# State of an mLSTM's first half: tokens times weighted keys, then times the value weights, in place of that half's values

## The diff under test

The first half's values are no longer computed. Their share of the state, the sum over tokens of weighted key times value, is taken as (tokens times weighted keys) times the value weights: eight units of kind a, 4 steps each, give a matrix of 1024 x 512 (`a_mat`), and `first_pe` multiplies it by the columns of vm0 and vm1 before these are split. vm0 and vm1 keep four tiles each; the keys' sum over tokens, once the ones column of the values, is a matmul of its own (`sums_pe`). v0 goes ahead of qm, vm0 and vm1, the gate rows are cut in three parts, the four tiles of raw tokens are loaded a second time, and the memory's steps stand between the value units.

```diff
-IN_PIECES = [("km", CKM), ("vm0", CVM), ("vm1", CVM + CW), ("qm", CQM)]
-for _x, _g in (("v", 0), ("k", 0), ("v", 1), ("k", 1), ("k", 2), ("q", 0), ("v", 2), ("q", 1)):
+IN_PIECES = [("km", CKM), ("v0", 2 * AW), ("qm", CQM), ("vm0", CVM), ("vm1", CVM + CW)]
+for _x, _g in (("k", 0), ("v", 1), ("k", 1), ("k", 2), ("q", 0), ("v", 2), ("q", 1)):
...
-SPLIT = [PIECE[name] for name in ("km", "vm0", "vm1", "v0", "k0")]
+SPLIT = [PIECE[name] for name in ("km", "v0", "vm0", "vm1", "k0")]
...
-            tiles = KD if name[1] == "m" else 1 if name[0] == "q" else 5 if name[1] == "0" else 2
-            units += [Unit("n", p, i, KD) for i in range(tiles)] + [Unit("s", p, 0, KD)]
+            tiles = range(4, 8) if name[:2] == "vm" else range(
+                KD if name == "km" else 1 if name[0] == "q" else 5 if name[1] == "0" else 2)
+            units += [Unit("n", p, i, KD) for i in tiles] + [Unit("s", p, 0, KD)]
+            if name == "v0":
+                units += [Unit("a", PRE, k, 4) for k in range(KD)]
...
+                if u == self.first["v0"] + 3:
+                    self.turn_pre_pe()
         return last
+
+    def pe_pre(self, u):
+
+        pe, s, unit = self.nc.tensor, self.s, self.units[u]
+        half = unit.i % 2
+        pe.wait_ge(s["xl_set"], self.turns[u, half])
+        for m in range(4):
+            if unit.i == 0:
+                pe.wait_ge(s["kwl_set"], m + 1)
+            x_hi, x_lo, out = self.x_hi[0][:, half, m, :], self.x_lo[0][:, half, m, :], self.ps[:, u % 2, 0:CW]
+            pe.matmul(out, x_hi, self.kw_hi[:, m, :], start=(m == 0), stop=False)
+            pe.matmul(out, x_hi, self.kw_lo[:, m, :], start=False, stop=False)
+            last = pe.matmul(out, x_lo, self.kw_hi[:, m, :], start=False, stop=(m == 3))
+        return last
+
+    def turn_pre_pe(self):
+
+        pe, h8 = self.nc.tensor, slice(0, H)
+        pe.wait_ge(self.s["g_pre"], 1)
+        for m in range(4):
+            last = pe.transpose(self.ps[:, 6, m * H:(m + 1) * H], self.rows_z[h8, m * P:m * P + P],
+                                self.c("ident", h8)[:, 0:H])
+        last.then_inc(self.s["g_trp"], 1)
+
+    def turn_pre_act(self):
+
+        act = self.nc.scalar
+        act.wait_ge(self.s["g_trp"], 1)
+        act.activation(self.wexp[:, 0:4].rearrange("p m h -> p (m h)"), self.ps[:, 6, 0:4 * H], ACT.Exp).then_inc(
+            self.s["g_trpd"], 1)
+
+    def weigh_pre(self, eng, m):
+
+        eng.wait_ge(self.s["g_trpd"], 1)
+        km = self.km_pre[:, m, :].rearrange("p (h c) -> p h c", h=H)
+        eng.tensor_tensor(km, km, bc(self.wexp[:, m, :], [P, H, DH]), ALU.mult).then_inc(
+            self.s["kwp_set" if eng is self.nc.gpsimd else "kwd_set"], 1)
+
+    def kept_act(self, i):
+
+        act, s = self.nc.scalar, self.s
+        for m in (2 * i, 2 * i + 1):
+            act.wait_ge(s[("kwp_set", "kwd_set")[i]], m % 2 + 1)
+            act.activation(self.kw_hi[:, m, :], self.km_pre[:, m, :], ACT.Copy).then_inc(s["kwh_set"], 1)
+
+    def kept_dve(self, i):
+
+        dve, s = self.nc.vector, self.s
+        if i == 0:
+            for m in (2, 3):
+                self.weigh_pre(dve, m)
+        for m in (2 * i, 2 * i + 1):
+            dve.wait_ge(s["kwh_set"], m + 1)
+            dve.tensor_tensor(self.kw_lo[:, m, :], self.km_pre[:, m, :], self.kw_hi[:, m, :].bitcast(F32),
+                              ALU.subtract).then_inc(s["kwl_set"], 1)
+
+    def sums_pe(self, i):
+
+        pe, s = self.nc.tensor, self.s
+        pe.wait_ge(s["kt_done"], 4)
+        for j in range(4):
+            out = self.ps[:, (4 if j < 3 else 5), (j % 3) * E + DV:(j % 3) * E + DV + 1]
+            for m in range(4):
+                last = pe.matmul(out, self.km_pre[:, m, j * P:(j + 1) * P], self.root_col[:, m:m + 1], start=(m == 0),
+                                 stop=(m == 3))
+        last.then_inc(s["n_pre"], 1)
+
+    def first_pe(self, i):
+
+        pe, p = self.nc.tensor, PIECE[f"vm{i}"]
+        self.wait(pe, self.units[self.first["vm0"] - 5].free)
+        self.pe_weights(p, 0)
+        self.pe_weights(p, 1)
+        for h in range(4 * i, 4 * i + 4):
+            for k in range(KD):
+                w = self.slot(p, k // 4)[:, (k % 4) * CW + (h % 4) * DV:][:, 0:DV]
+                last = pe.matmul(self.state_at(0, h)[:, 0:DV], self.a_mat[:, k, h * DH:(h + 1) * DH], w, start=(k == 0),
+                                 stop=(k == KD - 1))
+        last.then_inc(self.s["s_pre"], 1)
...
+        if q in (2, 3):
+            eng.wait_ge(self.s["s_pre"], q - 1)
...
+        if unit.kind == "a":
+            return self.xt[:, :, unit.i * P:(unit.i + 1) * P]
...
+            if v == self.first["v0"] + 4:
+                self.weigh_pre(self.nc.gpsimd, half)
...
+            if u == self.first["v0"] + 1:
+                self.logs_act(1)
+            if v == self.first["v0"] + 4:
+                self.turn_pre_act()
...
+        elif unit.kind == "a":
+            dst, scale = self.a_mat[:, i, :], self.par("g1")[:, i:i + 1]
...
+            if i < 4:
+                scale = self.rs_two[:, i:i + 1]
...
+        v0, qm, vm0, vm1, k0, v1 = (first[name] for name in ("v0", "qm", "vm0", "vm1", "k0", "v1"))
+        pre = v0 + 6
+        at[km + 7] += [("gates", 0)]
+        at[v0] += [("logs", 0), ("spread", 0)]
+        at[v0 + 3] += [("later", 0), ("kept", 0), ("pre", 0), ("kept", 1), ("pre", 1)]
+        for i in range(KD - 2):
+            at[pre + i] += [("pre", i + 2)]
+        at[v0 + 5] += [("later", 1)]
+        for i, u in enumerate((pre + 5, pre + 5, pre + 6, pre + 6)):
+            at[u] += [("keys", i)]
+        at[pre + 3] += [("split", 0)]
+        at[pre + 5] += [("split", 1)]
+        at[qm] += [("gates", 1), ("sums", 0), ("gates", 2)]
+        at[qm + 1] += [("first", 0), ("gates", 3), ("split", 2)]
+        at[qm + 2] += [("gates", 4)]
+        at[qm + 3] += [("gates", 5)]
+        at[vm0] += [("decay", 0)]
+        for i, u in enumerate((qm + 1, qm + 1, qm + 2, qm + 3)):
+            at[u] += [("weigh", 4 + i)]
...
+        at[vm0 + 2] += [("mem", 0), ("first", 1), ("state", 0)]
+        at[vm0 + 3] += [("mem", 2)]
+        at[vm1] += [("mem", 1)]
+        at[vm1 + 1] += [("mem", 3)]
+        at[vm1 + 2].insert(0, ("split", 3))
+        at[vm1 + 3] = [("split", 4), ("split", 5), ("split", 6)] + at[vm1 + 3] + [("mem", 4)]
+        at[vm1 + 4] += [("state", 1)]
+        at[k0] += [("mem", 5)]
+        at[k0 + 1] += [("mem", 6), ("hmt", 0)]
+        at[k0 + 3] += [("mem", 7)]
+        at[k0 + 4] += [("hmt", 1)]
...
+        self.spread_dve(0)
         dve.wait_ge(s["g_ln"], 1)
-        link(dve.tensor_tensor(a[h8, :], z[f8, :], a[f8, :], ALU.subtract))
-
         keep = self.c("keep", h8)
+        link(dve.tensor_tensor(a[h8, pre], z[f8, pre], a[f8, pre], ALU.subtract))
         link(dve.tensor_scalar(z[h8, pre], z[h8, pre], keep[:, 0:1], keep[:, 1:2], ALU.mult, ALU.add))
         link(dve.tensor_scalar(a[h8, pre], a[h8, pre], keep[:, 0:1], None, ALU.mult))
         link(dve.tensor_tensor_scan(b[:, pre], a[h8, pre], self.zero[:], 0.0, ALU.add, ALU.add))
+        link(dve.tensor_tensor(z[h8, pre], z[h8, pre], b[:, pre], ALU.subtract))
+        link(dve.tensor_tensor_scan(m[:, pre], self.zero[:], z[h8, pre], 0.0, ALU.add, ALU.max))
+        dve.tensor_scalar(z[h8, pre], z[h8, pre], m[:, HALF - 1:HALF], None, ALU.subtract).then_inc(s["g_pre"], 1)
...
+        for c in range(4):
+            sp.wait_ge(s["x_sq"], c + 5)
+            sp.dma_start(self.xt[:, c, :], t["xt"][:, c]).then_inc(self.xb_in[c], 16)
```

More of the change, by code:

```diff
@@ L200, in __init__ @@
         for u, unit in enumerate(self.units):
-            self.first.setdefault(NAMES[unit.piece], u)
+            self.first.setdefault(unit.name, u)
         self.plan_units()
@@ L220, in __init__ @@
         self.xt_in = [sem(f"xt_in{i}") for i in range(TILES)]
+        self.xb_in = [sem(f"xb_in{i}") for i in range(4)]
         self.dve = Chain(nc.vector, sem("dve_c"))
@@ L280, in plan_units @@
         self.split = [u for u, unit in enumerate(self.units) if unit.kind == "n" and unit.piece in SPLIT]
-        self.kq = [u for u, unit in enumerate(self.units) if unit.kind == "n" and NAMES[unit.piece][0] in "kq"
-                   and NAMES[unit.piece] != "km"]
+        self.turns = {}
+        for u, unit in enumerate(self.units):
+            for half in (0, 1) if u in self.split else (unit.i % 2,) if unit.kind == "a" else ():
+                self.turns[u, half] = len(self.turns) + 1
+        self.kq = [u for u, unit in enumerate(self.units) if unit.kind == "n" and unit.name[0] in "kq"
+                   and unit.name != "km"]
     def kq_info(self, w):
         unit = self.units[self.kq[w]]
-        name = NAMES[unit.piece]
+        name = unit.name
         g = int(name[1])
@@ L294, in turned @@
     def turned(self, u):
-        name, last = NAMES[self.units[u].piece], self.units[u + 1].kind == "s"
+        name, last = self.units[u].name, self.units[u + 1].kind == "s"
```

(143 more changed lines are left out.)

122 lines of the change are left out of this document (73 added, 49 removed).

## What the kernel has to compute

```python
    h = _rmsnorm(x, norm1_g)
    z = jnp.einsum('btd,de->bte', h, w_in)
...
    b = jnp.cumsum(lf, axis=1)
...
    num = dec[..., None] * jnp.einsum('bthd,bhde->bthe', q, C) + jnp.einsum('btsh,bshe->bthe', wqk, v)
    den = dec * jnp.einsum('bthd,bhd->bth', q, n) + jnp.sum(wqk, axis=2)
    h = num / jnp.maximum(jnp.abs(den), jnp.exp(-m_t))[..., None]
...
    ws = jnp.exp(b[:, -1:, :] - b + ig - m_new[:, None, :])
    C_new = dstate[..., None, None] * C + jnp.einsum('bsh,bshd,bshe->bhde', ws, k, v)
    n_new = dstate[..., None] * n + jnp.einsum('bsh,bshd->bhd', ws, k)
```

## Where the time went without the edit

| what | value |
|---|---|
| median of three runs | 608.27 us |
| the profiled execution's own time | 607.59 us |
| span of its slowest core (core 2) | 605.8 us |
| spans of all cores | 603.4 to 605.8 us |
| TensorE busy | 580.8 us (96%) |
| VectorE busy | 281.8 us (47%) |
| ScalarE busy | 182.4 us (30%) |
| GpSimd busy | 144.0 us (24%) |
| granted clock of the cores | 0.994 to 0.997 |
| moved by DMA | 112.83 MB, mean 186 GB/s |

### Its profile

The page is one execution under the profiler, slowest core; times in us unless marked ns, Lnnn a source line. Parts: engine busy times, 40 slices in busy tenths (PEclk is TensorE's granted clock), DMA queues, the critical chain, the costliest instruction groups (busy, mean ns, idle before and its releaser), DMA issues.

```text
span 605.8 us, 9521 instructions; the slowest of 8 cores (603.4 to 605.8 us)
## 1 busy us (share of the span) xinstructions
PE 580.8 (96%) x3968; PEld 485.0 (80%) x3968; DVE 281.8 (47%) x516; ACT 182.4 (30%) x368; POOL 144.0 (24%) x109
## 2 busy tenths in 40 slices
PE   1899999989999999999999999999999999999998
PEld 1788887868879787885445477988889999999998
DVE  2479567980206548489289753234543230000000
ACT  3444654352333337432121111224540220000000
POOL 3434555565572848330000000000000000000000
PEclk9999999989999999999999999999999999999999
DMA  8976293089309714007469557557249998766860
GB/s 231 329 230 196 76 236 70 1 208 144 66 14 265 165 63 156 1 1 264 157 202 307 182 213 256 187 195 270 85 156 316 334 343 308 283 248 212 268 198 13
DMA packets 20714, 112.83 MB, mean 186 GB/s; under 512 B 2832, under 2 KB 5776, under 8 KB 11408
## 3 DMA queue, kind: packets, MB, share of 16 engines
q1 hardware_dynamic: 20672, 112.24, 61.1%
HBM read 109.58 MB, written 13.64 MB: 203 GB/s over the span
## 4 chain that ended last, share of the span: by engine, by line
PE 74%; DVE 13%; POOL 4%; DMA 3%; issue 2%; ACT 2%; SPq 0%; POOLq 0%; ACTq 0%; DVEq 0%
PE ps L391 39%; PE ps L409 8%; PE ps L411 7%; PE ps L410 7%; DMA w<-i_w_pieces 3%; DVE acc L1468 3%; POOL w_lo L468 2%; DVE sc L1217 2%; POOL x_lo L492 2%; PE ps L1202 1%; PE ps L1278 1%; PE ps L1033 1%; POOL ww L1042 1%; PE ps L1246 1%; DVE own L920 1%
## 5 line engine op out<-in xcount | busy, mean ns | idle before, releaser
L409 PE MATMUL ps<-w_hi,x_hi 128*128 128x512 f32 x272 | 112.3, 413 | 18.3 <-DVE w_lo L468 13.5
L492 POOL TENSOR_TENSOR x_lo<-xa,x_hi 128x512 fp32r<-128x512 f32 x68 | 94.8, 1396 | 114.1 <-ACT x_hi L486 114.1
L410 PE MATMUL ps<-w_lo,x_hi 128*128 128x512 f32 x272 | 108.4, 399 | 0.0
L411 PE MATMUL ps<-w_hi,x_lo 128*128 128x512 f32 x272 | 108.3, 398 | 0.0
L486 ACT ACTIVATE x_hi<-xa 128x512 fp32r<-128x512 f32 x68 | 42.7, 631 | 128.1 <-PE ps L411 93.3
L409 PEld LDWEIGHTS ps<-w_hi,x_hi 128*128 128x128 f32 x272 | 51.7, 190 | 32.2 <-issue 16.4
L411 PEld LDWEIGHTS ps<-w_hi,x_lo 128*128 128x128 f32 x272 | 52.0, 191 | 12.6
L410 PEld LDWEIGHTS ps<-w_lo,x_hi 128*128 128x128 f32 x272 | 52.2, 192 | 10.4
L391 PE MATMUL ps<-w,xr 128*128 128x512 f32 x136 | 60.4, 595 | 0.0
L1468 DVE SCALAR_TENSOR_TENSOR acc<-w,xs,acc 128x512 f32<-128x512 f32 x67 | 55.9, 834 | 3.7 <-DMA w<-i_w_pieces 1.1
L391 PEld LDWEIGHTS ps<-w,xr 128*128 128x128 f32 x136 | 25.3, 190 | 29.4 <-issue 29.2
(11 more groups left out here) (285 smaller groups left out, 841.4 us busy)
## 6 DMA issues: line engine op xcount, KB each, us to landing
w<-i_w_pieces SPq DMA_DIRECT2D x45, 1024.0 KB, 8.2
w_last<-i_w_pieces SPq DMA_DIRECT2D x9, 1024.0 KB, 8.9
kmt<-i_w_pieces SPq DMA_DIRECT2D x8, 1024.0 KB, 10.0
w_late<-i_w_pieces SPq DMA_DIRECT2D x8, 1024.0 KB, 9.3
w<-i_w_down SPq DMA_DIRECT2D x7, 704.0 KB, 6.6
xa<-i_xa SPq DMA_DIRECT2D x8, 512.0 KB, 15.4
xt<-i_xt SPq DMA_DIRECT2D x8, 512.0 KB, 14.5
w_late<-i_w_down SPq DMA_DIRECT2D x4, 704.0 KB, 7.1
```

The costliest lines, as they stand in the source:

```text
L409: pe.matmul(out, x_hi, w_hi, start=(k == 0), stop=False)
L410: pe.matmul(out, x_hi, w_lo, start=False, stop=False)
L411: last = pe.matmul(out, x_lo, w_hi, start=False, stop=(k == KD - 1))
L492: pool.tensor_tensor(self.x_lo[q][:, half], self.x_part(v, half), self.x_hi[q][:, half].bitcast(F32), ALU.subtract).then_inc(s["xl_set"], 1)
```

## On the chip

New time over old: 0.994, so faster.

The changed kernel is a little faster: its ratio to the kernel before is 0.994, 95% interval 0.9923 to 0.9956, so about 604.7 us of 608.36 (0.994 x 608.36), a gain of 3.7 us. The two executions behind the ratio took 604.31 and 605.57 us; two others, in which some cores had a lower granted clock than the rest of the chip, are left out. The span of the profiled execution's slowest core went from 605.8 to 602.5 us.

The account below looks back on a forecast made before the run. TensorE, busy nearly without a gap, was taken to set the time. Removing 50.9 us and adding 36.1 us saves 14.8 us; with 3 us of waits against some 2 us idle before, it predicted 595 us, from 590 to 602.

Parts of the forecast that it names:

- the sum of TensorE's work: Over the changed stages on TensorE: 50.9 us removed less 36.1 us added, a balance of 14.8 us.
- the keys' sums: Added on TensorE: 16 products of one column, 32 records at the pace of 64 in 7.8 us, 3.9 us.
- the products with the value weights: Added on TensorE: 64 products, 9 us if the pace of 32 in 4.5 us holds, up to 15 otherwise.
- The removed work: On TensorE: eight tiles of vm0 and vm1 at 5.8 us, 46.4 us, plus the first half's state, 4.5 us.
- The eight new units: Added on TensorE: 12 products each at the same shape, half a tile each, 8 x 2.9 = 23.2 us.
- The waits: TensorE waiting for operands: 3 us allowed in all, against some 2 us idle in the second stretch before.
- The loop of the new units: Unit of 2.9 us against GpSimd's 1.39 us lo half, behind ScalarE's eviction and hi half: about level with TensorE.
- the weighted keys' lo parts: On VectorE they queue behind gate rows; their wait is part of the 3 us allowed in all.
- The strongest way to a slower kernel: VectorE delivers the keys' weights late, TensorE stands some 18 us, about 611 us; slower was given 0.06.

## Afterwards

### Why the prediction was wrong

The forecast was 595 us, between 590 and 602, from 14.8 us less work on TensorE and about 1 us more waiting; the change gave 604.7 us. The direction was right, the size was not.

**Main cause: TensorE's clock.** The step that failed is the sum of TensorE's work: it took every added product at the pace that such products have at the full clock, and put what they do to the clock at nothing. In the changed kernel the keys' sums, 16 products of one column, are 32 records that keep TensorE busy for 5.0 us. While they run the granted clock falls to 0.50, 1.2 GHz, and on the profiled core it comes back at about 150 us: a broadcast of the gates takes 2.0 us instead of 1.1, a unit of qm 3.7 instead of 2.0. With the same 16 products streaming 128 equal columns instead of one, the clock stayed at 1.00 on six of eight cores and at 0.81 or more on the other two, and from the start of the sums to the end of the first half of the products with the value weights it took 12.8 us instead of 17.5. So 4.7 us of the gain were lost to this one fall on six of the cores, and 3.1 us on the two where it was shorter. It is the largest single loss. The forecast priced the sums at 3.9 us, which is right at the full clock (3.8 us on a core where the clock fell only at their end), and asked only how long they take, not what they do to the work behind them. The kernel before showed that the clock can fall: from 120 to 140 us its mean on the slowest core was 0.91, as it went to 0.50 behind a wait of 1.0 us.

The Trainium skill, page "TensorE: Matmul & The Clock Gate", section "Part 1: The HAM clock gate", has the array at 1.2 GHz unless recent activity releases it to 2.4 GHz. The trace agrees on the two levels, with granted 0.50 and 1.00; here the clock fell while the profile showed TensorE busy.

**The removed work was sized well.** Eight tiles at 5.8 us, 46.4 us: TensorE's split products from km's end to k0's took 150.8 us before (624 records) and 106.1 us after (432), 44.7 us less (the times from each record's start to the next, idle time taken off, on the slowest core of each). Both have a part at half clock; with half of that part taken off, an estimate, they are 149.3 and 103.0 us, 46.3 less. The eight new units, tokens times weighted keys, were put at 23.2 us and took 23.1.

**The products with the value weights were sized low.** The sum used 9 us, the pace of the state products that they replace, with 15 as the other bound. In the changed kernel the first half, partly at half clock, took 6.7 us and the second, at the full clock, 6.0; with the sums widened the first half took 6.0 as well. So 64 such products cost 12.0 us at the full clock, 3.0 over the term, though their form, a stationary operand of 64 columns and 128 columns streamed, is that of the old ones but for one column. What sets their pace was not tried.

**The waits fell elsewhere than forecast, and they cost twice.** The forecast allowed 3 us for them in all. The loop of the new units, a hi half on ScalarE and a lo half on GpSimd for each, kept up but for its start. There TensorE waited 2.5 us on the profiled core for the weighted keys' lo parts, behind the own half's gate rows on VectorE, as was feared (on the other cores about 2 us, the larger part for an eviction on ScalarE), and on three cores the clock fell to 0.50 behind it. With these rows put behind the keys it waited 1.4 us, and the clock stayed. Not foreseen: GpSimd weighs the own half's four keys, 4.7 us, ahead of the lo part of vm0's next tokens, TensorE stands for 2.9 us, and on seven of eight cores the clock falls to 0.50 once more behind it. With the weighings put later the wait fell to 0.3 us on one core and 1.3 on another, and no core went to half clock there.

**The strongest way to a slower kernel**, VectorE handing over the first half's weights some 18 us late, did not come: the wait on that path was 2.5 us at most.

**The balance.** The changed units lie in one stretch, which took 196.6 us before and 194.3 us after (medians of the eight cores). If half of the time that TensorE worked at 0.50 is counted as lost, which is an estimate, the 196.6 us are 192.0 of work at the full clock, 2.9 of waits and 1.7 lost to the clock; the 194.3 us are 181.4, 5.6 and 7.4. The forecast meant 13.8 us less (14.8 less 1) and 2.3 came, so 11.5 are missing. Of these 5.7 are the clock. Another 4.2 are work, which fell by 10.6 instead of 14.8, with 3.0 of them the products with the value weights. The last 1.7 are waits, which grew by 2.7 instead of 1 (rounding leaves 0.1 too much).

With the sums widened, the weighings later and the gate rows behind the keys, all three together, the ratio to the kernel before was 0.9785, which is 595.2 us at 608.3 us for the kernel before. That this is the forecast's number is in part luck: over 4 us less work was saved than the sum has, but the 1.7 us that the kernel before loses to the clock went too, which the sum hasn't. On another chip, on the four cores that kept the full clock in that stretch with the three edits, the change took 606.7 us and the three edits 596.9 (medians of the profiled spans); the stretch took 194.7 and 184.7 us, and the loss to the clock went from 8.2 us to none, the waits from 5.2 to 2.8.

### What to carry to other kernels

A term of a sum is two prices: how long the work takes, and what clock it leaves to the work behind it. Look at the granted clock beside the busy share, since a stretch at 100% busy and clock 0.50 loses as much as one half idle; here 16 one-column products cost up to 4.7 us in this way, and widening them to 128 columns brought that back. When stages are moved or cut short, look again at what stands ahead of the next unit's operands on the helper engines: here 4.7 us of work on GpSimd cost a wait of 2.9 us and a fall of the clock.

### What was not expected of the hardware

A one-column product was no cheaper than one of 128 columns: at the full clock the records of either start 0.112 us apart. The 5.0 us of the one-column sums against 3.8 are the fall of the clock during them, behind which they start 0.213 us apart.

The fall needs no idle time of TensorE: from 120 to 160 us it shows 20.00 of 20 us busy in both stretches, and the clock is 0.50 from 140 to 150 all the same. Behind the wait of 2.9 us the fall comes too, on seven of eight cores, and in the kernel before behind a wait of about 1 us on all eight, so the traces have both kinds.

The same kernel does not get the same clock everywhere: the kernel before takes 608.4 us in the first measurement and 632.1 and 631.2 us on the two chips of the experiments. On these two some stretches show a third granted level. Two lines of the three edits on the second of them, first core 0, then core 4:

```profile
170.00:180.00 10.00, 9.28 (x50) 7.31 (x50) 8.70 (x7) 6.36 (x17) 8.78 (x7) 0.81 0.56 113
170.00:180.00 10.00, 10.00 (x84) 8.70 (x83) 8.46 (x7) 6.16 (x18) 8.98 (x7) 1.00 0.56 107
```

The 0.81 is neither of the two levels, and cores 0 to 3 have it together there. The Trainium skill, page "TensorE: Matmul & The Clock Gate", section "Seeing it yourself", tells of a peak-current limit that takes a whole die to 13/16 of the clock, 0.8125. The 0.81 agrees. It isn't always the whole die: on the first of the two chips, with the three edits, cores 4 and 5 have 0.81 from 170 to 180 us, while cores 6 and 7 of the same die have 1.00. And the changed kernel in its first measurement has 1.00 from 190 to 450 us on all eight cores.
